# The place of the tokens' first feature tile in the stream of weight tiles

## What was changed

The tile `("x", 0)` is appended to the stream behind gate tile (3,5) instead of (3,2). Gate tiles (3,3), (3,4) and (3,5) move up one place each. What is computed, and TensorE's order of steps, stay as they are; the static plan of buffers and of ScalarE's and VectorE's jobs is worked out again from the new stream.

```diff
-TOKENS_AFTER = {("gate", 3, 2): (0,), ("gate", 3, 7): (1,), **{("retV", d, 1): (d + 2,) for d in range(KT - 2)}}
+TOKENS_AFTER = {("gate", 3, 5): (0,), ("gate", 3, 7): (1,), **{("retV", d, 1): (d + 2,) for d in range(KT - 2)}}
```

## The computation

```python
u = rmsnorm(h, norm_mix_g)
qa, ka, va, qr, kr, vr, gr_out, g_a, g_r = split(u @ w_in)
y_da = diff_attention(qa, ka, va, lam, lam_init, da_head_g)    # 8 heads, two softmax maps each, ALiBi
y_ret = head_rms(retention(qr, kr, vr)) * silu(gr_out)         # 4 heads, with decay
h = h + (sigmoid(g_a) * (y_da @ w_proj_da) + sigmoid(g_r) * (y_ret @ w_proj_ret)) @ w_out
h = h + square(relu(rmsnorm(h, norm_mlp_g) @ w_up)) @ w_down
out = rmsnorm(h, final_norm_g)[:, 16:]
```

## Where the time went without the edit

| of core 2 | busy us | share of span |
| --- | --- | --- |
| TensorE matmul (PE) | 536.6 | 95% |
| TensorE weight load (PEld) | 448.6 | 79% |
| VectorE (DVE) | 382.6 | 67% |
| ScalarE (ACT) | 319.5 | 56% |

### Its profile

The page is one execution under the profiler, slowest core; times in us unless marked ns, Lnnn a source line. Parts: engine busy times, 40 slices in busy tenths (PEclk is TensorE's granted clock), DMA queues, the critical chain, the costliest instruction groups (busy, mean ns, idle before and its releaser), DMA issues.

```text
span 567.6 us, 7096 instructions; the slowest of 8 cores (556.1 to 567.6 us)
## 1 busy us (share of the span) xinstructions
PE 536.6 (95%) x2716; PEld 448.6 (79%) x2716; DVE 382.6 (67%) x508; ACT 319.5 (56%) x416; POOL 0.2 (0%) x4
## 2 busy tenths in 40 slices
PE   2999899999999999999899999999999899999995
PEld 1978576997897798777588888888888677888884
DVE  3897572283576777668767966524426779998985
ACT  4876363443336454555778655354326667867772
POOL 0000000000000000000000000000000000000000
PEclk9999899999999999996999999999999989999999
DMA  8999829014102312369646465474329999999981
GB/s 235 330 337 333 268 61 299 10 39 148 37 1 76 111 30 83 111 180 321 195 130 241 148 191 207 159 237 171 113 75 278 327 329 335 324 342 335 323 296 38
DMA packets 30530, 110.71 MB, mean 195 GB/s; under 512 B 3520, under 2 KB 3904, under 8 KB 30368
## 3 DMA queue, kind: packets, MB, share of 16 engines
q1 hardware_dynamic: 30352, 110.05, 59.9%
q10 hardware_dynamic: 144, 0.20, 0.1%
HBM read 109.71 MB, written 0.52 MB: 194 GB/s over the span
## 4 chain that ended last, share of the span: by engine, by line
PE 81%; DMA 6%; DVE 6%; ACT 4%; issue 2%; SPq 0%; DVEq 0%; ACTq 0%
PE psum L682 22%; PE psum L683 22%; PE psum L684 21%; DMA w_raw<-in_w 4%; PE psum L814 3%; PE psum L813 3%; PE psum L916 3%; PE psum L722 2%; DMA xt_raw<-in_xt 2%; PE psum L706 2%; PE psum L820 1%; DVE w_lo L670 1%; DVE xt_raw L1345 1%; PE psum L838 1%; ACT xt_hi L1053 1%
## 5 line engine op out<-in xcount | busy, mean ns | idle before, releaser
L670 DVE TENSOR_TENSOR w_lo<-w_raw,w_hi 128x1024 fp32r<-128x1024 f32 x170 | 199.2, 1219 | 46.3 <-ACT w_hi L1053 45.8
L1053 ACT ACTIVATE w_hi<-w_raw 128x1024 fp32r<-128x1024 f32 x170 | 174.6, 1057 | 78.5 <-DMA w_raw<-in_w 49.4
L682 PE MATMUL psum<-xt_hi,w_hi 128*128 128x348 f32 x192 | 63.4, 330 | 11.4 <-DVE xt_lo L1334 11.4
L683 PE MATMUL psum<-xt_lo,w_hi 128*128 128x348 f32 x192 | 62.5, 326 | 0.0
L684 PE MATMUL psum<-xt_hi,w_lo 128*128 128x348 f32 x192 | 62.4, 325 | 0.0
L682 PEld LDWEIGHTS psum<-xt_hi,w_hi 128*128 128x128 f32 x192 | 36.8, 192 | 12.8 <-issue 12.1
L682 PE MATMUL psum<-w_hi,xo_hi 128*128 128x512 f32 x84 | 36.8, 438 | 4.5 <-DVE w_lo L670 4.5
L1118 ACT ACTIVATE z<-z,few 128x1044 f32<-128x1044 f32 x16 | 18.7, 1167 | 35.2 <-DVE few L1413 31.6
L683 PEld LDWEIGHTS psum<-xt_lo,w_hi 128*128 128x128 f32 x192 | 36.7, 191 | 0.0
L684 PEld LDWEIGHTS psum<-xt_hi,w_lo 128*128 128x128 f32 x192 | 36.7, 191 | 0.0
L1408 DVE CUSTOM_DVE_ANT_0 z<-psum,bias 128x1044 f32<-128x1044 f32 x16 | 19.9, 1246 | 24.2 <-PE psum L814 24.1
(11 more groups left out here) (214 smaller groups left out, 1090.7 us busy)
## 6 DMA issues: line engine op xcount, KB each, us to landing
w_raw<-in_w SPq DMA_DIRECT2D x184, 512.0 KB, 13.9
xt_raw<-in_xt SPq DMA_DIRECT2D x8, 522.0 KB, 11.5
x_raw<-in_w SPq DMA_DIRECT2D x8, 512.0 KB, 6.3
decay<-in_decay SPq DMA_DIRECT2D x1, 1504.0 KB, 11.2
bias<-in_dist SPq DMA_DIRECT2D x1, 522.0 KB, 4.0
xo_raw<-in_xo SPq DMA_DIRECT2D x1, 512.0 KB, 16.7
xq<-in_x_own SPq DMA_DIRECT2D x1, 512.0 KB, 17.4
x_res<-in_x_own SPq DMA_DIRECT2D x1, 512.0 KB, 19.1
```

Of the source, the lines that this page charges most:

```text
L670: return engine.tensor_tensor(lo[:, :], raw[:, 0:lo.shape[-1]], hi[:, :].bitcast(F32), ALU.subtract)
L682: nc.tensor.matmul(out, st_hi, mv_hi, start=first, stop=False)
L683: nc.tensor.matmul(out, st_hi, mv_lo, start=False, stop=False)
L1053: return nc.scalar.activation(dst, src, func, scale=scale)
```

## Measured

The edit hardly moved the run time (-0.35%).

The change took the kernel from a median of 569.69 us to 566.86 us, each over 22 runs on the same chip. The ratio to the kernel before is 0.9965, with a 95% interval from 0.9952 to 0.9978; on 569.7 us that is 2.0 us less, 1.3 to 2.7 us. The profiled execution took 567.27 us. They are not why the medians lie further apart (2.8 us) than the ratio says: without them the means are 569.05 and 567.00 us, 2.05 us apart, and the medians still lie 2.7 us apart. The size of the gain is known no better than the interval says.

What follows compares the result with a forecast made beforehand. The prediction took TensorE as the bound, fed by VectorE's fixed order of small jobs. From 1.0 us of stop, 0.3 us given back and perhaps 1.6 us of clock, it held 1.0 to 1.5 us likely: 568.2 us (565.0 to 570.8).

Steps and rivals of the forecast that it cites:

- The stop shortens by 1.0 us: Ahead of gate (3,3): its rest starts at 278.50 us, not 279.50, so 1.0 us of TensorE's 2.08 us idle goes.
- Some 0.3 us are given back ahead of gate (3,6): The token job then stands ahead of gate (3,6) and may give some 0.3 us back.
- The clock: Behind the stop, eight matmuls from 281.57 us: about 1.6 us more if a shorter stop leaves the clock alone.
- The rest of (3,3) might slip in ahead of z: Behind the last score pass: if this rest goes ahead of VectorE's z, all 2.08 us of TensorE's idle go.
- Each gate tile lands one transfer earlier: Gate tiles (3,3) to (3,5) land about one transfer earlier; their rounding and rests should precede the tokens' tile too.
- Most of the gain reaches the end: Later stages wait on TensorE's steps, so most of a gain should reach the end, on the slowest core.
- The way to slower: Ahead of retU 0: late rounding or tokens' rest stops TensorE 2 us or more, lowering its clock; about 573 us, chance 0.12.

## Review

### Why the prediction came true, and what it sized too small

The forecast was 568.2 us (565.0 to 570.8), a gain of 1.5 us; the kernel took 566.86 us. The ratio to the kernel before is 0.9965 (0.9952 to 0.9978), a gain of about 2.0 us (1.3 to 2.7 us); the medians, 569.69 and 566.86 us, lie 2.8 us apart. The likeliest gain was put at 1.0 to 1.5 us. Whole times alone could not say that this was too little, as their interval holds 1.5 us; the stretch of work that the change touches does. The chance of 0.2 for faster by over 0.5% and of 0.68 for within 0.5% left the main weight where the ratio fell.

**The main cause.** TensorE's float32 products need, of each tile, a rest that VectorE works out. VectorE worked on the rest of the tokens' tile 0 (1.08 us), for which nothing was waiting, ahead of the rest of gate tile (3,3), for which TensorE stood still. The change puts that job behind gate (3,5). Between the first matmul of gate (3,2) and the transposes of T 7 seven of eight cores took 12.36 to 12.39 us before and all take 10.07 us after. With VectorE's job moved alone, and loads and roundings as before, this stretch was 10.07 us on all eight cores; with loads and roundings as after and VectorE's job put back, it was 12.35 to 12.40 us on five cores and 10.85 us on three. The mean of the eight cores' spans says the same: 571.24 us for the kernel before on that chip, 569.25 us with VectorE's job moved alone (1.99 ± 0.54 us less), 570.72 us with loads and roundings alone (0.52 ± 0.60 us less). The order of that one job is the cause.

- **The stop shortens by 1.0 us.** Forecast and found: 2.08 us before, 1.07 us after, on each of the eight cores. The forecast could be this exact because VectorE's jobs stand in a fixed order, so the 1.00 us between the starts of the token job and the next (278.50 and 279.50 us) is what the waiting tile gets back. That VectorE takes its jobs in order is also what the Trainium skill states (DVE: scalar operands, raw-bit mode, write accounting and state across instructions, "5. Flops that outlive an instruction"), and the trace agrees: the order of rests in it is the program's.
- **Some 0.3 us are given back ahead of gate (3,6),** where the token job now stands. Found: 0.21 us, in two matmul starts 0.33 and 0.34 us apart from the one before instead of 0.23. 1.0 us less 0.2 us is about the 0.75 us by which the stretch fell on the one core (10.82 to 10.07 us) that had kept its clock before.
- **The clock.** This is the term that was sized too small. The prediction priced the fall of the clock behind the stop at 1.6 us, rightly: 12.37 less 10.82 us is 1.55 us. But it held that a stop of about 1 us may still lower the clock, and so its likeliest case of 1.0 to 1.5 us holds little or nothing of this term. Behind the stop of 1.07 us no core's clock fell. So on seven of eight cores the stretch gave 2.3 us: 1.0 us of stop and 1.55 us of clock, less 0.2 us given back.
- **The rest of (3,3) might slip in ahead of z (VectorE's job for the last scores), and then all 2.08 us go.** The plan did not do this. Done by hand on top of the change, it took away the whole stop and another 1.06 us of the stretch (9.0 us), and gave 574.67 us against 577.54 us for the kernel before on that chip, a ratio of 0.9943 (0.9911 to 0.9975). The stretch fell by less than the stop: against the core of the kernel before that kept its clock it is 10.82 less 9.01, or 1.8 us, as about 0.4 us come back ahead of gate (3,6).
- **Each gate tile lands one transfer earlier.** True as a mean of the cores: against the first matmul of gate (3,2), tiles (3,3), (3,4) and (3,5) land 1.7, 1.5 and 1.5 us earlier than before, and the rounding of (3,3) starts 10.3 us ahead of that matmul and not 5.8. It is worth nothing in the stretch: even before, (3,3) had landed 9.7 us or more ahead of that matmul on every core, and the run with loads and roundings alone had the whole stop.
- **Most of the gain reaches the end.** It does. From the transposes of T 7 to the last instruction the mean over the cores is 276.8 us before and 276.5 us after; the mean span fell by 2.6 us, 2.1 us of it in the stretch.
- **The way to slower**, a token job or rounding late for retU 0, did not come. In the kernel after the token job ends at about 282.1 us on the slowest core, some 4 us ahead of T 7 at 286.18 us, and retU 0 comes behind that.

Left open is whether the 0.5 us by which the mean span fell outside the stretch (0.2 ahead of it, 0.3 behind it) belong to the change. Falls of the clock at other places differ from core to core in both kernels (between 250 and 260 us five cores were below full clock before and four after) and may explain part of it, but that was not tested. The times of the slowest core alone do not tell the two halves of the change apart (ratios of 0.9972 and 0.9980, with intervals that overlap); that verdict rests on the traces of the eight cores and on the mean of their spans, which is 1.47 ± 0.67 us apart.

### What to carry to other kernels

Where one engine works off a fixed list for another, read what stands in front of the job that is waited for, and when that job's own user comes: a job whose user comes much later can go behind the ones needed now, at no cost but the little it takes from their slack. Price such a stop twice, in its length and in the clock behind it, by reading the spacing of the matmuls that follow; here the second part (1.55 us) was larger than the first (1.0 us). And where the gain is half a per cent of the whole, compare the stretch that the change touches on every core: it told 10.07 from 12.37 us in one profiled run of each, where the time of the slowest core left the two halves of the change apart by less than its noise. The mean of all cores' spans over the same runs is the next best: it told them apart at no further cost.

### What the runs showed of the hardware

- **A stop of about 2 us in front of the same matmuls lowered the clock on most cores, not on all.** Behind 2.08 us it fell on 12 of 16 cores (7 of 8 in the kernel before, 5 of 8 with VectorE's job put back), to matmuls 0.43 us apart for about eight of them, from the higher level of 2.4 GHz to the one of 1.2 GHz. Behind 1.07 us at the same place it fell on none of 24 (the kernel after, VectorE's job moved alone, and the tokens' tile behind gate (3,3), where 0.49 us more of stop followed 2.1 us later).
- **The length of a stop is not the whole condition.** Some 25 us earlier, the kernel after has a stop of 1.00 us on core 3, behind nine short transposes and six matmuls, and there the clock does fall 1.7 us later. From the timeline of TensorE:

```profile
250.46 1.14 PE L820 MATMUL psum<-ident,z 128*128 128x128 f32 x9
...
252.60 0.39 PE L684 MATMUL psum<-w_hi,xo_lo 128*128 128x512 f32 x1
253.98 0.40 PE L813 MATMUL psum<-ks,q_hi 128*128 128x348 f32 x1 [1.00 <-issue]
...
255.36 0.42 PE L813 MATMUL psum<-ks,q_hi 128*128 128x348 f32 x1
255.71 0.66 PE L814 MATMUL psum<-ks,q_lo 64*128 64x348 f32 x1
```

The clock granted there, from the same core's stretches of 10 us:

```profile
240.00:250.00 10.00, 10.00 (x65) 10.00 (x64) 6.73 (x11) 3.54 (x5) 0.00 (x0) 1.00 0.23 58
250.00:260.00 10.00, 9.00 (x34) 6.09 (x33) 6.56 (x11) 7.35 (x12) 0.00 (x0) 0.83 0.97 289
260.00:270.00 10.00, 9.06 (x42) 6.93 (x42) 9.06 (x16) 7.37 (x13) 0.00 (x0) 1.00 0.98 333
```

Four of the eight cores after, and five before, are below 1.00 in that stretch. Nor does the length sort them: in the kernel before the clock fell there behind stops of 0.51 and 0.59 us (cores 5 and 3) and not behind one of 0.82 us (core 7). What tells this place from the other was not tested. The Trainium skill (TensorE: Matmul & The Clock Gate, "What's actually happening") has the clock at either of two levels, 1.2 or 2.4 GHz; the traces of the kernels before and after agree, with matmuls of 512 columns 0.43 or 0.23 us apart. The traces of the four experiments differ from it in other stages, as the next point shows.

- **In the second set of runs less clock was granted.** The mean clock of a core was 0.949 to 0.967 in the four experiments and 0.986 to 0.999 in the kernel after, and the kernel before took 577.54 us there against 569.69 us. All four traces there have stretches at a granted clock of 0.81, which neither kernel's trace of the first set has. From 440 to 450 us, with TensorE busy throughout, the first row is core 5 with VectorE's job moved alone, where matmuls of 512 columns start 0.26 us apart, and the second is core 2 of the kernel before, where they start 0.23 us apart:

```profile
440.00:450.00 10.00, 10.00 (x40) 8.33 (x39) 9.42 (x10) 6.21 (x7) 0.00 (x0) 0.81 1.00 314
...
440.00:450.00 10.00, 10.00 (x46) 7.98 (x46) 9.97 (x11) 6.33 (x6) 0.00 (x0) 1.00 1.00 328
```

Whether this goes with the chip or with the time of the runs is not shown. The stretch that the change touches held none of it: there both sets agree within 0.01 us (10.07 us with VectorE's job behind gate (3,5)).
